# Own tokens' keys and queries as products of quarters in a stage of their own, in a decoder block on eight cores

**Profiler page.** The page is one execution under the profiler, slowest core; times in us unless marked ns, Lnnn a source line. Parts: engine busy times, 40 slices in busy tenths (PEclk is TensorE's granted clock), DMA queues, the critical chain, the costliest instruction groups (busy, mean ns, idle before and its releaser), DMA issues.

```text
span 4460.5 us, 69123 instructions; the slowest of 8 cores (4453.4 to 4460.5 us)
## 1 busy us (share of the span) xinstructions
PE 4354.2 (98%) x22578; PEld 2085.2 (47%) x22578; DVE 2757.3 (62%) x3810; ACT 1545.6 (35%) x2622; POOL 604.2 (14%) x1044
## 2 busy tenths in 40 slices
PE   6999999999999999999999989999999999999999
PEld 3544445454455555555544434444444434444444
DVE  3446661012566666666646878766678887766668
ACT  4534541024455555555532232213021233122120
POOL 0000000000011111111011241111111142111111
PEclk9999999999999999999999999999999999999999
DMA  7551223432466667676457635555558655555554
GB/s 200 173 117 48 64 68 63 97 70 64 95 128 136 127 123 141 126 140 119 94 156 195 184 76 87 89 90 86 86 147 213 180 150 83 88 86 88 89 90 142
DMA packets 243529, 512.67 MB, mean 115 GB/s; under 512 B 98928, under 2 KB 111216, under 8 KB 234480
## 3 DMA queue, kind: packets, MB, share of 16 engines
q0 software_dynamic: 112320, 304.15, 38.8%
q1 hardware_dynamic: 130864, 204.10, 15.6%
HBM read 618.65 MB, written 130.68 MB: 168 GB/s over the span
## 4 chain that ended last, share of the span: by engine, by line
PE 91%; DVE 3%; DMA 2%; issue 2%; ACT 1%; DVEq 0%; ACTq 0%; SPq 0%; POOL 0%; POOLq 0%
PE bank L990 39%; PE bank L897 23%; PE bank L883 11%; PE bank L914 10%; PE bank L1008 2%; PE bank L905 2%; PE bank L931 2%; PE bank L943 2%; DVE tw L796 1%; DMA xt<-xe 1%; DMA gt<-gz 1%; PE bank L949 1%; DVE acc L1581 1%; PE bank L861 1%; DMA tw<-wyc 0%
## 5 line engine op out<-in xcount | busy, mean ns | idle before, releaser
L990 PE MATMUL bank<-H,tw 128*128 128x512 bf16 x4480 | 984.3, 381 | 18.2 <-DVE t L1447 8.9
L990 PE MATMUL bank<-U,tw 128*128 128x512 bf16 x4480 | 975.2, 379 | 21.2 <-ACT s L1156 10.2
L897 PE MATMUL bank<-hO,w 128*128 128x512 bf16 x3968 | 910.5, 380 | 0.0
L990 PEld LDWEIGHTS bank<-H,tw 128*128 128x128 bf16 x4480 | 439.6, 98 | 553.8 <-issue 30.7
L990 PEld LDWEIGHTS bank<-U,tw 128*128 128x128 bf16 x4480 | 436.5, 98 | 555.2 <-issue 32.6
L897 PEld LDWEIGHTS bank<-hO,w 128*128 128x128 bf16 x3968 | 381.2, 98 | 428.7 <-issue 2.8
L796 DVE TENSOR_TENSOR tw<-tw,tw 128x1024 bf16<-128x1024 bf16 x640 | 463.6, 724 | 47.1 <-PE bank L914 6.6
L914 PE MATMUL bank<-hO,w 128*128 128x512 bf16 x2048 | 478.9, 380 | 0.0
L1336 DVE SCALAR_TENSOR_TENSOR kst<-bank,gvec,rb 128x512 bf16<-128x512 f32 (+1 forms) x154 | 293.3, 1904 | 259.7 <-ACT rb L1076 259.7
L1447 DVE TENSOR_TENSOR t<-bank,s 128x512 f32<-128x512 f32 x320 | 218.6, 690 | 280.2 <-PE bank L990 241.1
L1873 POOL DMA_DIRECT2D tw<-w_ff x448 | 236.7, 529 | 1067.3 <-PE bank L990 1066.8
(11 more groups left out here) (129 smaller groups left out, 4182.9 us busy)
## 6 DMA issues: line engine op xcount, KB each, us to landing
tw<-w_ff POOLq DMA_DIRECT2D x448, 256.0 KB, 4.7
w<-w_in POOLq DMA_DIRECT2D x115, 512.0 KB, 8.0
xt<-xe SPq DMA_DIRECT2D x32, 1024.0 KB, 6.4
gz<-zst POOLq DMA_DIRECT2D x128, 256.0 KB, 4.6
gt<-gz SPq DMA_DIRECT2D x32, 1024.0 KB, 12.7
tw<-wdc POOLq DMA_DIRECT2D x96, 256.0 KB, 5.9
vn_a<-vst SPq DMA_DIRECT2D x138, 128.0 KB, 2.0
acc<-xT SPq DMA_DIRECT2D x16, 1024.0 KB, 24.9
```

The lines of the kernel that those rows point to most:

```text
L897: mm = eng.matmul(psum[job.bank][:, 0:job.ncols], lhsT=wt[:, 128 * c:128 * c + 128], rhs=rhs, start=c == 0, stop=c == NCH - 1)
L990: mm = eng.matmul(psum[3 * (q.i % 2) + r][:, :], lhsT=wblock(q, wname)[:, 128 * c:128 * c + 128], rhs=src[:, op, c, :], start=first and c ...
```

**Old kernel.**

| | before |
|---|---|
| time, median of 4 runs | 4462.61 us |
| profiled execution | 4461.99 us |
| its span, slowest core | 4460.5 us (cores 4453.4 to 4460.5) |
| TensorE busy | 4354.2 us, 98% |
| VectorE busy | 2757.3 us, 62% |
| ScalarE busy | 1545.6 us, 35% |
| chain that ended last | PE 91%, DVE 3%, DMA 2% |
| DMA, mean over the span | 115 GB/s |
| granted TensorE clock | 0.995 |

**Reference program.**

```python
def rmsnorm(x, g):
    xf = x.astype(jnp.float32)
    y = xf * lax.rsqrt(jnp.mean(xf * xf, axis=-1, keepdims=True) + EPS)
    return (y * g.astype(jnp.float32)).astype(x.dtype)
...
    h = rmsnorm(x, norm1_g[l])
    proj = h @ w_in[l]                                            # (B, T, IN_COLS)
    qa = rmsnorm(proj[..., OFF_QA:OFF_KA].reshape(shp_a), q_norm_a[l])
    ka = rmsnorm(proj[..., OFF_KA:OFF_VA].reshape(shp_a), k_norm_a[l])
    va = proj[..., OFF_VA:OFF_QB].reshape(shp_a)
    for g, (window, dilation) in enumerate(DIL_PATTERNS):         # (128,1), (512,4), (2048,16)
        o_g, lse_g = dilated_group(qa[:, :, g], ka[:, :, g], va[:, :, g], slopes_a[g], window, dilation)
    ...
    alpha = jax.nn.softmax(jnp.stack(lses, axis=0), axis=0)
    o_a = jnp.sum(alpha[..., None] * jnp.stack(outs, axis=0), axis=0)
    qb = rmsnorm(proj[..., OFF_QB:OFF_KB]..., q_norm_b[l])        # 16 query heads, 2 key heads
    kb = rmsnorm(proj[..., OFF_KB:OFF_VB]..., k_norm_b[l])
    o_b, _ = banded_attention(qb, kb, vb, slopes_b, 1, B_WINDOW - 1, sinks_b[l]...)
    gate_a = jax.nn.sigmoid(proj[..., OFF_GA:OFF_GB])
    gate_b = jax.nn.sigmoid(proj[..., OFF_GB:IN_COLS])
    merged = gate_a * (o_a @ w_branch_a[l]) + gate_b * (o_b @ w_branch_b[l])
    x = x + merged @ w_out[l]
    h2 = rmsnorm(x, norm2_g[l])
    x = x + jnp.square(jax.nn.relu(h2 @ w_ff1[l])) @ w_ff2[l]
```

**Patch.** The keys and queries of the core's own tokens leave the head-by-head products and the attention's steps. A new stage between keys/values and attention computes them in 33 pairs of heads, each as two quads (NKQ = 66) of seven products of eight matmuls, with weights in a layout of their own (w_kq), sums of weight blocks on VectorE, and three combined operands (kT) in place of the halo's tile; a fourth combination overwrites one quarter of hO, which is saved in DRAM (hx) and restored after the stage. Queries are stored in DRAM (qs) and loaded unit by unit in the attention. The halo's keys are interleaved with the value blocks. The attention's steps keep their gate tiles (now 104 of 128 in the steps, 8 before and 16 behind) and the copies of later weights.

```diff
-STEPS, NG, TAIL, QLEAD = 160, 128, 20, 6
-
-def c_order():
-
-    first = [("q", i) for i in range(QLEAD)]
-    rows = []
-    done = 0
-    for s in range(STEPS):
-        q = [("q", s + QLEAD)] if s + QLEAD < STEPS else []
-        want = (s + 1) * (NG - TAIL) // STEPS
-        rows.append((q, [("g", i) for i in range(done, want)]))
+STEPS, NG, TAIL, LEAD = 160, 128, 16, 8
+
+def gate_steps():
+
+    weight = [4 if s % 20 in range(4, 12) else 3 for s in range(STEPS)]
...
+        slabs = [(GA1, 512, 0), (GA1, 512, 512), (GA0, 512, 0), (GA0, 512, 512), (GB, 256, 0)]
+        heads = [(GA1, h) for h in range(8)] + [(GA0, h) for h in range(8)] + [(GB, h) for h in range(2)]
...
+                nblock += 1
+                if nblock % 5 == 0 and len(heads) > 2:
+                    gk, h = heads.pop(0)
+                    self.cols.append(("c", OFF_KA + (1024 if gk is GA1 else 0) + 128 * h, 0))
+                    self.halo_head(gk, h, pc)
+                    pc += 1
+                if nblock % 5 == 3 and ncomb < 12:
+                    self.add("tcomb", i=ncomb)
+                    ncomb += 1
...
+        nk = self.tail.nk
+        f0 = self.nf_halo
+        self.key_banks = list(self.bank_free)
+        self.v_total, self.k_total = list(self.stage_uses), list(self.k_uses)
+        for q in range(nk):
+            self.add("kquad", i=q)
+        for u in range(3):
+            self.add("qload", i=u)
+        for g in (GA0, GA1, GA2, GB):
+            self.add("kload", g=g, i=0)
+            self.add("vload", g=g, i=0)
+        self.add("restore")
+        self.add("esx")
...
-            row, ng = per_step[st]
-            for kind, i in row:
-                job(kind, i)
-            if not row:
-                self.flush()
...
+                if u + 2 < NU:
+                    self.add("qload", i=u + 2, n=u)
...
+PAIRS = []
+for i_ in range(4):
+    for g_ in (GA2, GA0, GA1):
+        PAIRS.append(("k", g_, (2 * i_, 2 * i_ + 1)))
+PAIRS.append(("k", GB, (0, 1)))
+for i_ in range(4):
+    h_ = 2 * i_
+    PAIRS += [("q", GA0, (5 * h_, 5 * h_ + 5)), ("q", GB, (5 * h_ + 3, 5 * h_ + 4)), ("q", GA1, (5 * h_ + 1, 5 * h_ + 6)),
+              ("q", GB, (5 * h_ + 8, 5 * h_ + 9)), ("q", GA2, (5 * h_ + 2, 5 * h_ + 7))]
+NKQ = 2 * len(PAIRS)
...
+        if q.kind == "K":
+            names = [(q.i, "P1")]
+            if q.i:
+                names += [(q.i - 1, "P4"), (q.i - 1, "s22")]
+            names += [(q.i, "P6")] + ([(q.i - 1, "s12")] if q.i else [])
+            names += [(q.i, "P5")] + ([(q.i - 1, "s21")] if q.i else [])
+            names += [(q.i, x) for x in ("P2", "P7", "s11", "P3")]
+            return names + ([(q.i, "P4")] if q.i == NKQ - 1 else [])
...
+    def operand(q, op, c):
+        if q.kind != "K":
+            return (U if q.kind in "EY" else H)[:, op, c, :]
+        t = 512 * q.p
+        if op in (T2, T3, T4):
+            return kT[op][:, c, t:t + 512]
+        t += 0 if op in (B11, B21) else 1024
+        return hO[:, c + (8 if op in (B21, B22) else 0), t:t + 512]
...
+        def key_sum(q, x):
+
+            m = 4 * q.i + ("11", "22", "12", "21").index(x)
+            e.wait_ge(S["f_sq"], F0 + m + 1)
+            if m < 2:
+                after(e, plan.key_banks[6 + m])
+                e.wait_ge(S["f_ln"], F0)
+            else:
+                e.wait_ge(S["f_ln"], F0 + m - 1)
+            eng.matmul(psum[6 + m % 2][:, :], lhsT=ones[:], rhs=sq[m % 4][:], start=True,
+                       stop=True).then_inc(S["f_sum"], 1)
...
+        def key_quad(q):
+            if q.i >= 2:
+                e.wait_ge(S["f_out"], F0 + 4 * (q.i - 2) + 4)
+            prod_done(e, q.i, "P1")
+            e.wait_ge(S["x_norm"], 32)
+            eng.copy(out=ks1[q.i % 2][:], in_=psum[3 * (q.i % 2)][:, :]).then_inc(S["snap"], 1)
+            if q.i:
+                o = quads[q.i - 1]
+                key_factor(o, "22")
+                key_square(o, "21")
+                key_factor(o, "12")
+                key_factor(o, "21")
+            key_square(q, "11")
+            key_factor(q, "11")
+            key_square(q, "22")
+            key_square(q, "12")
...
+        def quarter_comb(i):
+
+            x, part = divmod(i, 4)
+            c = slice(2 * part, 2 * part + 2)
+            d = slice(8 + 2 * part, 10 + 2 * part)
+            b11, b12, b21, b22 = hO[:, c, 0:1024], hO[:, c, 1024:2048], hO[:, d, 0:1024], hO[:, d, 1024:2048]
+            e.wait_ge(S["x_tc0"], 32)
+            e.wait_ge(S["x_tc1"], 32)
+            after(e, plan.far_done)
+            op = ALU.subtract
+            if x == 0:
+                o, a, b = kT[T3][:, c, :], b22, b12
+            elif x == 1:
+                e.wait_ge(S["tcomb"], part + 1)
+                o, a, b, op = kT[T2][:, c, :], kT[T3][:, c, :], b11, ALU.add
+            elif x == 2:
+                e.wait_ge(S["tcomb"], 4 + part + 1)
+                o, a, b = kT[T4][:, c, :], b21, kT[T2][:, c, :]
+            else:
+                after(e, plan.values_done)
+                e.wait_ge(S["hx_out"], 16)
+                e.wait_ge(S["tcomb"], 12)
+                o, a, b = b12, b12, b11
+            eng.tensor_tensor(out=o, in0=a, in1=b, op=op).then_inc(S["tcomb"], 1)
...
+        def key_c21(q):
+            prod_done(e, q.i, "P4")
+            e.wait_ge(S["snap"], q.i + 1)
+            e.wait_ge(S["t15"], q.i + 1)
+            eng.tensor_tensor(out=ks1[q.i % 2][:], in0=key_bank(q, 1), in1=ks1[q.i % 2][:],
+                              op=ALU.add).then_inc(S["kc"], 1)
...
+        def key_out(q, x):
+
+            y = ("11", "22", "12", "21").index(x)
+            m = 4 * q.i + y
+            kind, g, heads = PAIRS[q.n]
+            o, t = QUARTER[x]
+            src = {"11": key_bank(q, 0), "22": k15[:], "12": k16[q.i % 2][:], "21": ks1[q.i % 2][:]}[x]
+            r = rb[m % 4][:]
+            slot = 2 * (q.n % 2) + o
+            if kind == "k":
+                gcol = gvec[:, 3:4] if g is GB else gvec[:, 1:2]
+            else:
+                gcol = gvs[:, 2:3] if g is GB else gvs[:, 0:1]
+            e.wait_ge(S["gvs"], 1)
+            e.wait_ge(S["c_small"], 64)
+            e.wait_ge(S["f_rb"], F0 + m + 1)
+            if q.n < 2:
+                after(e, plan.halo_done)
+                after(e, plan.values_done)
+            else:
+                e.wait_ge(S[f"h_out{slot}"], 16 * (q.n // 2))
+            dst = perm(hst[slot], g.d, g.Lq, 1024 * t + 512 * q.p, 512)
+            if g.d > 1:
+                src = src.rearrange("p (u r) -> p u r", r=g.d)
+                r = r.rearrange("p (u r) -> p u r", r=g.d)
+            eng.scalar_tensor_tensor(out=dst, in0=src, scalar=gcol, in1=r, op0=ALU.mult,
+                                     op1=ALU.mult).then_inc(S["f_out"], 1)
+
+        def key_quad(q):
+            o = quads[q.i - 1] if q.i else None
+            if q.i == 0:
+                for x in range(4):
+                    weight_sum(e, eng, q, x)
+            if o:
+                key_c21(o)
+            e.wait_ge(S["snap"], q.i + 1)
+            prod_done(e, q.i, "P6")
+            if q.i >= 2:
+                e.wait_ge(S["f_out"], F0 + 4 * (q.i - 2) + 3)
+            eng.tensor_tensor(out=k16[q.i % 2][:], in0=key_bank(q, 1), in1=ks1[q.i % 2][:],
+                              op=ALU.add).then_inc(S["t16"], 1)
+            if o:
+                key_out(o, "22")
+                e.wait_ge(S["f_out"], F0 + 4 * o.i + 2)
+            prod_done(e, q.i, "P5")
+            eng.tensor_tensor(out=k15[:], in0=key_bank(q, 2), in1=ks1[q.i % 2][:], op=ALU.add).then_inc(S["t15"], 1)
+            if o:
+                key_out(o, "12")
+                key_out(o, "21")
+            prod_done(e, q.i, "P7")
+            e.wait_ge(S["t15"], q.i + 1)
+            eng.tensor_tensor(out=k15[:], in0=key_bank(q, 1), in1=k15[:], op=ALU.add).then_inc(S["kc"], 1)
+            if q.p and q.i + 1 < NKQ:
+                for x in range(4):
+                    weight_sum(e, eng, quads[q.i + 1], x)
+            key_out(q, "11")
+            prod_done(e, q.i, "P3")
+            e.wait_ge(S["t16"], q.i + 1)
+            eng.tensor_tensor(out=k16[q.i % 2][:], in0=key_bank(q, 2), in1=k16[q.i % 2][:],
+                              op=ALU.add).then_inc(S["kc"], 1)
+
...
+        def store_pair(n):
+            kind, g, heads = PAIRS[n]
+            for o, x in enumerate(heads):
+                e.wait_ge(S["f_out"], F0 + 4 * (2 * n + 1) + 3 + o)
+                dst = ks[g.name][x, :, g.halo:g.ktot] if kind == "k" else qs[x]
+                eng.dma_start(out=dst, in_=hst[2 * (n % 2) + o][:]).then_inc(S[f"h_out{2 * (n % 2) + o}"], 16)
...
+            elif k == "restore":
+                prod_done(e, NKQ - 1, "P5")
+                e.wait_ge(S["hx_out"], 16)
+                eng.dma_start(out=hO[:, 0:8, 1024:2048], in_=hx[:, :, :]).then_inc(S["hx_in"], 16)
+            elif k == "qload":
+                u = it.i
+                pair_stored("q", UNITS[u][0], u)
```

(112 more changed lines are left out.)

526 lines of the change are left out of this document (288 added, 238 removed).

**Effect.** Change in run time: +6.3%.

The changed kernel takes 4750.3 us (median) against 4462.61 us; the ratio is 1.0628, with a 95% interval of 1.0583 to 1.0673. The kernel is slower by some 280 us, where 4545 us was predicted.

A forecast was written before the change was run, and what follows sets the result against it. The prediction took TensorE to bound the kernel nearly everywhere. It summed -116 (matmuls), +60 (new stage), +120 (attention's steps) and +20 (turn) to +84 us, so about 4545 us, range 4410 to 4660.

The forecast's parts named there:

- The direction: Whole kernel: slower at chance 0.66, against faster 0.30 and same 0.04.
- the price of the attention's steps without their query products: Attention's 160 steps: bound by DMA and the chain of waits between engines at some 4.3 us each, +120 us.
- The matmuls saved: Own keys and queries: 3696 matmuls for 4224, the 528 saved at 0.220 us all on the path, -116 us.
- The new stage gives back 60 us: New stage: column sums wait behind VectorE's permuting outputs and weight sums, 2 us for each of 32 dilated quads.
- The turn into the attention, +20 us: Between new stage and attention: keys, values, queries and the restored quarter are loaded at once, costing 20 us.
- The rival in the prediction: New stage and steps: undilated pairs absorb VectorE's lag, transfers pack closer, steps 3.7 us, kernel 4400 us; faster given 0.30.

**Why the prediction was wrong.**

The direction was right, slower, but the time was 4741 us (ratio 1.0628) and not 4545 us, outside the range of 4410 to 4660 us. The step that failed is the price of the attention's steps without their query products.

The main cause of the measured outcome: the attention's steps lost the query products that had kept TensorE busy in each of them, and what was left in the steps could not be run at the speed of its matmuls, for two reasons at once. The gates fill only 104 of 160 steps, in whole tiles of 16 matmuls, so in 56 steps TensorE has 1.1 us of work and waits for the chain from scores to output (3.8 us where it was measured); and the transfers of 7.1 us, copies of later weights among them, were pressed into 4.8 us, so that stores of outputs left their slots late. With the copies issued beside the new stage's quads and the gates' matmuls dealt out evenly, the 160 steps took 617 us for 768 us and the kernel 4549 us for 4741 us. With the copies moved alone the steps took 742 us and the kernel 4669 us; with the even dealing alone they took 738 us and 4674 us. So 192 of the 280 us lost come back by these two edits together, and neither is the cause alone.

Step by step:

- The matmuls saved, 528 at 0.22 us, -116 us. Right: with keys and queries written densely, in token order, the new stage ran in 860 us, and 3696 products and 264 sums at 0.22 us are 871 us, for 987 us of the 4488 matmuls in their old places.
- The new stage gives back 60 us, 2 us for each of 32 quads with dilation, through VectorE's permuting writes. Right in mechanism, and too small by a quarter: with the permutation left out the stage took 860 us for 940 us, 80 us less, and TensorE was busy in 800 of 800 us for 757 of 800 us. The writes are 2.5 us permuting and 0.75 us dense in the changed kernel as before:

```profile
L1500 DVE SCALAR_TENSOR_TENSOR hst<-k,gvs,rb x80: 741/744/2668, 1158.8 to 1705.2; 128x512 bf16<-128x512 f32 x80
L1500 DVE SCALAR_TENSOR_TENSOR hst<-k,gvec,rb x52: 742/2492/2514, 780.6 to 1147.7; 128x512 bf16<-128x512 f32 x52
```

  The Trainium skill, page "SBUF — State Buffer", section "Door 1: The DMA port swizzle (why `[64,N]` ≈ `[32,N]`)", says that each access which crosses to a new line of 16 bytes pays a penalty; the permuting write puts neighbouring results 256 or 1024 bytes apart, and its 2.5 us for 0.75 us agrees with that.

- The turn into the attention, +20 us. The sign was right, but the turn and the gates behind the steps took 44 us more: one gate tile waited 39 us for the restored quarter of the activations, while the DMA share was 1.02.
- The attention's steps, +120 us. This is the step that failed. The prediction took 4.3 us a step, between the 3.5 us of matmuls and the 5.0 us of transfers at the old efficiency, and named DMA and the chain of waits as what would hold it. Measured were 768.4/160 = 4.8 us, 236 us more than the matmuls ask for, with both of these at work but each dearer. Two things in it were wrong. It compared averages: 3.5 us of matmuls per step, where there are steps of 4.6 us with a gate tile and steps of 1.1 us without one, and a chain that took 3.8 us; dealing the matmuls out evenly is worth 125 us of steps once the copies are gone (742 us to 617 us). And 4.3 us is less than its own 5.0 us of transfers, so it let these pack closer, which they did (188 GB/s at a share of 0.87, for 133 GB/s at 0.68), but without the cost in landing times: a store of an output, 3.9 us before, took 11.6 us, and with six slots for outputs VectorE waited up to 11.28 us and TensorE up to 7.92 us.
- The clock was left out, a term put at nothing. Idle for 106 of 550 us, TensorE was granted 0.92 of its full clock, a mean of its two levels, 1.2 and 2.4 GHz; a matmul of the steps took 443.6/3106 = 0.143 us on average, and 501.7/3872 = 0.130 us in the kernel with both edits, where the clock was 0.99. By an estimate from these two that is about 41 us of 550 us on top of the waits. The mean clock alone does not give the loss: with the gates dealt out evenly and the copies left in the steps it was 0.91, but a matmul took 420.98/3197 = 0.132 us, as the low clock fell into long waits (0.58 in one of 17.2 us, and 1.00 from 5 us behind it). The Trainium skill, page "TensorE: Matmul & The Clock Gate", section "HAM oscillation — how this bites in real kernels", describes waits between groups of matmuls that throw the clock back each time; the trace agrees, with 0.67 in a gate tile that followed waits of 0.27 and 1.85 us, 0.92 over the steps of the changed kernel, and 1.00 over those before.

The rival in the prediction, VectorE's lag absorbed and steps of 3.7 us, fell on both counts; but 3.85 us per step was reached once both hindrances were gone. Even then the kernel is 2% slower than before: against the 116 us saved stand 80 us for permuting writes, 40 us or so in the turn, and 85 us in the steps (617 us for the 532 us that their matmuls would take as before).

Two slips in the prediction's sum are too small to matter: 56 x 0.22 + 4 x 0.2 is 13.1 and not 13.2 us, and 0.8 us over 160 steps is 128 and not 120 us.

What stays open: how the 40 us of the turn share out between order and amount of transfers, since the run with the restored quarter loaded first gave no time that can be compared, and how much of the 85 us left in the steps is the single bank for outputs, which was not tried (TensorE still waited 33.0 of 550 us for the outputs in that bank to be read).

**What to carry to other kernels.**

Work that seems a burden beside a latency-bound stage may be its filler: before moving it to a cheaper place, look at what the stage does per step without it, step by step and not on average, and deal the remaining filler out in pieces as small as the gaps. When a stage shrinks, its transfers do not: divide the share of DMA by the new length, and move what nobody needs soon (here the copies of later weights) to a stage whose share is low. If an expected cause gives little when taken away alone, take away the second one with it before dropping either: here moving the copies gave 26 us in the steps and dealing the gates out evenly 30 us, and the two together 151 us.

**What was not expected of the hardware.**

With the DMA share at 0.87 to 0.92, stores of 128 KB from SyncE's queue landed in 11.6 to 14.6 us (median) for 3.5 to 4.0 us at shares of 0.51 to 0.68, though the copies were issued on GpSimd's queue. The Trainium skill, page "DMA: Bandwidth & Descriptors", section "Issuing engines are not separate DMA queues", says that transfers started by any engine run on the same 16 DMA engines and interleave there; the runs agree, since moving GpSimd's copies alone brought SyncE's stores from 11.6 to 4.0 us.
